# S5's output products in banks of their own behind the first product of the DeltaNet inverse, and four modulation tiles moved

## The diff under test

S5's output products leave the ring: they go to banks 0 to 3, behind `l`, with their own counts (`s5_sum`, `s5_copied`; these also take over the two counts of S5's chunk inputs, so that S5's outputs are the counts 5 to 8). `l` moves ahead of them on TensorE, and its drain on VectorE ahead of six modulation tiles. Two of those tiles stood ahead of `dec` and two ahead of `LT` before; two stood where they are now. The tiles 6 and 7 stay where they were. `Da` and `X`, which `l` fills, move to other places in SBUF, over parts of `raw[0]` and `wlo[0]`; the next load to `raw[0]` gets a wait for `d8t`. Lines that only rename the counts are left out.

```diff
-GDN_STAGES = [("gr",), ("kt", "vt"), ("lt",), ("at",), ("y",), ("l",),
+GDN_STAGES = [("gr",), ("kt", "vt"), ("lt",), ("at",), ("l",),
...
-        Da, DaT, Db, DbT, X = (diagonal(n, o) for n, o in (("Da", 120), ("DaT", 104), ("Db", 136),
-                                                           ("DbT", 144), ("X", 128)))
+        Da, DaT, Db, DbT, X = (diagonal(n, o) for n, o in (("Da", 20), ("DaT", 104), ("Db", 136),
+                                                           ("DbT", 144), ("X", 52)))
...
             for t in range(8):
                 ada0_tile(4, t)
+            sp.wait_ge(s5_copied, 8)
             for i in range(SC):
-                if i == 0:
-                    for q in range(4):
-                        wait_drained(sp, "y", q)
                 sp.dma_start(y_dram[i].rearrange("(g h) c -> h g c", h=GH),
                              u_rows[i * GH:(i + 1) * GH, :, :]).then_inc(y_out, 16)
...
+            sp.wait_ge(gdn_done, GDN_AT[("d8t", NH - 1)] + 1)
             for s in range(2):
                 load_slot(12 + s, s, cols(hy_w_out[0], 256 * s)(s))
...
+            for hd in range(NH):
+                wait_drained(pe, "lt", hd)
+                pair("l", hd, lt_block, eye_block)
+
             pe.wait_ge(scan_done, 1)
             pe.wait_ge(m_done, 16 * (SC - 1))
-            slots = [gp("y", n) for n in range(4)]
-            for q, _, _ in slots:
-                pe.wait_ge(drained[q % 4], q // 4)
+            pe.wait_ge(block_free, B_Z + 4)
 
             def lanes(r):
-                for n, (_, b, _) in enumerate(slots):
+                for n in range(4):
                     i, par = 8 * (n // 2) + r, n % 2
-                    yield bank[b][:, r * NC:], slice(64 * par, 64 * par + 64), i, 2 * i + par
+                    yield bank[n][:, r * NC:], slice(64 * par, 64 * par + 64), i, 2 * i + par
...
                     if r == 7:
-                        last.then_inc(gdn_done, 1)
-            for hd in range(NH):
-                wait_drained(pe, "lt", hd)
-                pair("l", hd, lt_block, eye_block)
+                        last.then_inc(s5_sum, 1)
...
                 mul_pair("x1", hd, DbT, X)
                 if hd == 0:
-                    pe.wait_ge(block_free, B_Z + 4)
+                    pe.wait_ge(s5_copied, 8)
                     pe.wait_ge(ada_used, 24)
...
             for n in range(4):
-                q, b, _ = gp("y", n)
-                act.wait_ge(gdn_done, q + 1)
+                act.wait_ge(s5_sum, 5 + n)
                 act.activation(u_pair[:, 8 * (n // 2):8 * (n // 2) + 8, n % 2, :],
-                               bank[b].rearrange("p (g c) -> p g c", c=NC), ACT.Copy).then_inc(drained[q % 4], 1)
+                               bank[n].rearrange("p (g c) -> p g c", c=NC), ACT.Copy).then_inc(s5_copied, 1)
...
             mod_parts(1, 2)
-            for t in range(2):
-                ada0_tile(4, t)
...
                 dve.tensor_copy(k_tok[:, hd, :, :], src).then_inc(free, 1)
-            for t in range(2, 4):
-                ada0_tile(4, t)
             for hd in range(NH):
                 src, free = product("lt", hd)
...
                 TTO(attnT[:, hd, :, :], src, dec[:, hd, :, :], MUL).then_inc(free, 1)
-            for t in range(4, 6):
+            for hd in range(NH):
+                src, free = pair("l", hd)
+                TTO(Da[:, hd, :, :], src, each(strict_lower), MUL).then_inc(free, 1)
+                wait_drained(dve, "l", hd)
+                TTO(X[:, hd, :, :], each(eye), Da[:, hd, :, :], SUB).then_inc(x0_done, 1)
+
+            for t in range(6):
                 ada0_tile(4, t)
             for hd in range(NH):
                 wait_drained(dve, "gr", hd)
...
             dve.wait_ge(scan_done, 1)
             dve.memset(sq_sum[:, :], 0.0).then_inc(sq_added, 8)
-
...
-            for hd in range(NH):
-                src, free = pair("l", hd)
-                TTO(Da[:, hd, :, :], src, each(strict_lower), MUL).then_inc(free, 1)
-                wait_drained(dve, "l", hd)
-                TTO(X[:, hd, :, :], each(eye), Da[:, hd, :, :], SUB).then_inc(x0_done, 1)
```

More of the change, by code:

```diff
@@ L265, in trunk @@
             "m_zeroed", "taps_summed", "taps_ready", "m_ready"))
-        u_out, u_in, p_sum, p_done, scan_done = (sem(n) for n in (
-            "u_stored", "u_rows_loaded", "chunk_inputs_summed", "chunk_inputs_ready",
+        u_out, u_in, s5_sum, s5_copied, scan_done = (sem(n) for n in (
+            "u_stored", "u_rows_loaded", "s5_banks_summed", "s5_banks_copied",
             "states_ready"))
-        y_out, y_in, skip_in, skip_done = (sem(n) for n in (
+        y_out, y_in, skip_in, skis5_copied = (sem(n) for n in (
             "y_stored", "y_loaded", "s5_skip_loaded", "s5_skip_added"))
@@ L407, in _ @@
             sp.wait_ge(k_done, 8)
-            sp.wait_ge(skip_done, 1)
+            sp.wait_ge(skis5_copied, 1)
             for j in range(1, SC):
@@ L699, in _ @@
                                              u_rows[:, 2 * i + par, :], start=True, stop=True)
-                    last.then_inc(p_sum, 1)
+                    last.then_inc(s5_sum, 1)
             def squares_summed(w_, heads):
@@ L717, in taps @@
                 pe.wait_ge(both_done, 1)
-                pe.wait_ge(p_done, 4)
+                pe.wait_ge(s5_copied, 4)
                 pe.wait_ge(block_free, B_QKV + 6)
@@ L1432, in _ @@
             for q in range(4):
-                act.wait_ge(p_sum, q + 1)
+                act.wait_ge(s5_sum, q + 1)
                 dst = (s_re, s_im)[q // 2]
                 act.activation(dst[:, 8 * (q % 2):8 * (q % 2) + 8, :],
-                               bank[4 + q].rearrange("p (i c) -> p i c", c=NC), ACT.Copy).then_inc(p_done, 1)
+                               bank[4 + q].rearrange("p (i c) -> p i c", c=NC), ACT.Copy).then_inc(s5_copied, 1)
             qkv(1)
@@ L1992, in _ @@
             step(TTO(skip[:, :, :], skip[:, :, :], ident[0:GH, 0:GH].unsqueeze(1).to_broadcast([GH, G, GH]), MUL))
-            TTO(m_in[0:GH, :, 0:GH], m_in[0:GH, :, 0:GH], skip[:, :, :], ADD).then_inc(skip_done, 1)
-            dve.wait_ge(skip_done, 1)
+            TTO(m_in[0:GH, :, 0:GH], m_in[0:GH, :, 0:GH], skip[:, :, :], ADD).then_inc(skis5_copied, 1)
+            dve.wait_ge(skis5_copied, 1)
             for r in range(1, 4):
@@ L2070, in _ @@
                 TTO(X[:, hd, :, :], each(eye), Da[:, hd, :, :], SUB).then_inc(x0_done, 1)
+            for t in range(6):
+                ada0_tile(4, t)
+            for hd in range(NH):
+                wait_drained(dve, "gr", hd)
+                TTO(qdT[:, hd, :, :], qdT[:, hd, :, :], cq[:, hd, :, :], MUL).then_inc(qd_done, 1)
+            lo(10, 0, 1024)
+            lo(11, 1, 1024)
+            for t in range(6, 8):
+                ada0_tile(4, t)
+            dve.wait_ge(scan_done, 1)
+            dve.memset(sq_sum[:, :], 0.0).then_inc(sq_added, 8)
             def onto(name, dst, op):
@@ L2439, in _ @@
                 step(pool.tensor_tensor(di, di, q_t[:, 0:n, :], ADD))
-            pool.wait_ge(p_done, 4)
+            pool.wait_ge(s5_copied, 4)
             pool.memset(m_in[:, :, :], 0.0).then_inc(m_zero, 1)
```

## The computation

```python
for i in range(DEPTH):
    mod = (silu(c) @ ada_w[i] + ada_b[i])[:, None, :]
    sh_m, sc_m, gt_m, sh_f, sc_f, gt_f = jnp.split(mod, 6, axis=-1)
    hn = rms_norm(h, norm_mix_w[i]) * (1.0 + sc_m) + sh_m
    y = even_mixer(hn, ...) if i % 2 == 0 else odd_mixer(hn, ...)
    h = h + gt_m * y
    hn = rms_norm(h, norm_ffn_w[i]) * (1.0 + sc_f) + sh_f
    h = h + gt_f * swiglu(hn, ffn_w_in[i], ffn_w_out[i])

# gated DeltaNet, per chunk of 64 and head
lower = jnp.where(strict, jnp.einsum('bhnid,bhnjd->bhnij', k_beta, k) * decay, 0.0)
lhs = lower + jnp.eye(CHUNK)
sol = lax.linalg.triangular_solve(lhs, rhs, left_side=True, lower=True, unit_diagonal=True)
attn = jnp.einsum('bhnid,bhnjd->bhnij', q, k) * decay
# S5
_, _, xr, xi = lax.associative_scan(combine, (a_re, a_im, bu_re, bu_im), axis=0)
y = einsum('lbgp,ghp->blgh', xr, c_re) - einsum('lbgp,ghp->blgh', xi, c_im) + d_skip * uf
y = gelu(y); y = y * sigmoid(y @ glu_w + glu_b)
```

## Where the time went without the edit

| | before |
|---|---|
| time, median of 3 runs | 1372.81 us (1372.78 to 1372.87) |
| the profiled execution's own time | 1370.22 us |
| its span, first to last instruction | 1368.6 us |
| TensorE (PE) busy | 1311.2 us, 96% |
| VectorE (DVE) busy | 725.9 us, 53% |
| ScalarE (ACT) busy | 508.0 us, 37% |
| GpSimd (POOL) busy | 137.6 us, 10% |
| share of TensorE in the chain that ended last | 89% |
| mean granted TensorE clock | 0.981 |

### Profiler output for the unedited kernel

How to read it: one execution, slowest core, us unless ns; L and a number is a source line. 1 busy time by engine, 2 the same in 40 slices (tenths; PEclk the granted TensorE clock), 3 DMA queues, 4 the chain that set the end, 5 groups by cost and what they waited for, 6 DMA issues and landing times.

```text
span 1368.6 us, 18749 instructions
## 1 busy us (share of the span) xinstructions
PE 1311.2 (96%) x7439; PEld 1090.5 (80%) x7439; DVE 725.9 (53%) x838; ACT 508.0 (37%) x596; POOL 137.6 (10%) x225
## 2 busy tenths in 40 slices
PE   5899999899899999999999999999899999999997
PEld 3588888888778888888787888887688888888886
DVE  4789767486756633446635365465553333333343
ACT  6454642353422221222323276565432321222232
POOL 6007986000000000000000000000000000000000
PEclk9999999999899999999998999999899999999999
DMA  9494553306267642447422222111333323433122
GB/s 316 144 153 153 177 132 88 99 17 230 61 216 245 222 138 75 118 140 245 152 77 92 94 77 70 61 47 54 93 92 92 92 69 92 121 107 102 57 83 75
DMA packets 201546, 163.24 MB, mean 119 GB/s; under 512 B 25422, under 2 KB 191531, under 8 KB 199435
## 3 DMA queue, kind: packets, MB, share of 16 engines
q1 hardware_dynamic: 198256, 136.24, 34.6%
q0 software_dynamic: 2720, 25.99, 5.2%
q10 hardware_dynamic: 506, 0.12, 0.0%
HBM read 157.21 MB, written 4.19 MB: 118 GB/s over the span
## 4 chain that ended last, share of the span: by engine, by line
PE 89%; DVE 4%; ACT 2%; SPq 2%; issue 2%; DMA 1%; DVEq 0%; ACTq 0%
PE banks L489 26%; PE banks L490 25%; PE banks L491 25%; PE banks L785 2%; PE banks L1148 1%; DMA ada_first<-in_ada_w_dram 1%; PE banks L1110 1%; PE banks L495 1%; SPq L376 1%; SPq L350 1%; PE banks L833 1%; PE banks L707 0%; PE banks L775 0%; PE banks L562 0%; PE banks L836 0%
## 5 line engine op out<-in xcount | busy, mean ns | idle before, releaser
L489 PE MATMUL banks<-hn_hi,whi 128*128 128x512 f32 x992 | 393.4, 397 | 11.0 <-DVE hn_lo L1801 7.4
L490 PE MATMUL banks<-hn_lo,whi 128*128 128x512 f32 x992 | 389.7, 393 | 0.0
L491 PE MATMUL banks<-hn_hi,wlo 128*128 128x512 f32 x992 | 389.6, 393 | 0.0
L1779 DVE TENSOR_TENSOR wlo<-raw,whi 128x2048 fp32r<-128x2048 f32 (+3 forms) x110 | 234.1, 2129 | 125.7 <-ACT whi L1332 60.0
L1332 ACT ACTIVATE whi<-raw 128x2048 fp32r<-128x2048 f32 (+1 forms) x66 | 123.1, 1866 | 314.9 <-PE banks L491 314.8
L489 PEld LDWEIGHTS banks<-hn_hi,whi 128*128 128x128 f32 x992 | 188.7, 190 | 51.3 <-issue 11.7
L491 PEld LDWEIGHTS banks<-hn_hi,wlo 128*128 128x128 f32 x992 | 188.4, 190 | 40.0
L490 PEld LDWEIGHTS banks<-hn_lo,whi 128*128 128x128 f32 x992 | 188.7, 190 | 38.1
L489 PE MATMUL banks<-ff_hi,whi 128*128 128x512 f32 x416 | 165.7, 398 | 2.4 <-DVE ada_acc L2197 1.6
L491 PE MATMUL banks<-ff_hi,wlo 128*128 128x512 f32 x416 | 162.2, 390 | 0.0
L490 PE MATMUL banks<-ff_lo,whi 128*128 128x512 f32 x416 | 162.0, 390 | 0.0
(11 more groups left out here) (470 smaller groups left out, 1625.1 us busy)
## 6 DMA issues: line engine op xcount, KB each, us to landing
raw<-in_ffn_w_in_dram SPq DMA_DIRECT2D x88, 512.0 KB, 4.9
ada_in<-in_ada_w_dram POOLq DMA_DIRECT2D x16, 1536.0 KB, 6.3
ada_in<-in_ada_w_dram SPq DMA_DIRECT2D x24, 512.0 KB, 4.3
raw<-in_ffn_w_out_dram SPq DMA_DIRECT2D x32, 384.0 KB, 3.8
raw<-in_sb_w_in_dram SPq DMA_DIRECT2D x24, 512.0 KB, 4.1
raw<-in_hy_w_in_dram SPq DMA_DIRECT2D x20, 512.0 KB, 6.2
raw<-in_ffn_w_out_dram SPq DMA_DIRECT2D x32, 320.0 KB, 3.4
ada_first<-in_ada_w_dram SPq DMA_DIRECT2D x8, 1024.0 KB, 15.4
```

Source lines behind the costliest of these rows:

```text
L489: pe.matmul(o, lh, rh, start=first, stop=False)
L490: pe.matmul(o, lh, rl, start=False, stop=False)
L491: return pe.matmul(o, ll, rh, start=False, stop=last)
L1779: TTO(wlo[s][:, 0:width], raw[s][:, 0:width], whi[s][:, 0:width].bitcast(F32), SUB)\
```

## Timing with the edit

About level: a run takes 0.31% more time than it did.

The changed kernel takes 1377.49 us (median of 9 executions, 1376.01 to 1380.99), against 1372.87 us of the kernel before (9 executions in turn with it). The ratio is 1.0031 (95% interval 1.002 to 1.0041): 4.6 us slower. The profiled execution took 1377.96 us itself, with a span of 1376.4 us; that of before took 1370.22 us.

The account below looks back on a forecast made before the run. TensorE was taken to bound the kernel, waiting in a chain up to x1; columns 2.5 to 3 us later and 1 us for slow matmuls were summed to plus 4 us, giving 1376.8 us, range 1371.5 to 1380.0.

Parts of the forecast that it names:

- TensorE gains: TensorE's chain up to x1: S5 ends about 1 us sooner, l's 2.15 us no longer behind it, x1 ready near 233 us.
- VectorE loses: VectorE's six tiles behind l: two waits of about 2.9 us, six end near 228.6 us, last two tiles at 239.8.
- The columns start 2.5 to 3 us later: Modulation columns in x1, and VectorE's additions to X behind them, start about 2.5 to 3 us later than before.
- TensorE stands still for about 6 us: TensorE, ready for x1 near 233 us, idles about 6 us because its columns wait for all 24 modulation tiles.
- the slow clock behind it costs 1 us: Matmuls after the pause: 1 us added, since before the FFN they took 0.63 us where the mean is 0.39.
- The other side: Loads land early, VectorE doesn't wait, its row ends near 234 us, x1 starts 3 us sooner: 1370 us; faster 0.12.

## Afterwards

### Why the prediction was right

The forecast was 1376.8 us, 4 us slower; measured were 1377.49 us, 4.6 us more than before. The way to it held, but two of its terms were off, in opposite directions, so that the number came this near is partly luck.

The main cause is that moving the four modulation tiles put six of them into one row on VectorE, with only two load buffers. VectorE waited 5.94 us for loads there, finished its 24th tile at 241.15 us, and TensorE, which sums the tiles' columns inside the inverse's first turn `x1`, stood still for 6.04 us. Behind that pause its granted clock was 0.53 of full speed from 241 to 254 us, where it was 1.00 before. This was taken apart on the chip: with the four tiles put back where they were, and all else as changed, the kernel took 1371.55 us; with the four tiles moved and nothing else changed it took 1376.54 us; and with six of the loads left out, so that VectorE scaled two loaded tiles again, 1371.83 us.

Point by point:

- *TensorE gains: S5 and the inverse's first turn come sooner.* Right. `d2`, the first product of the inverse, began 35.76 us after the first DeltaNet product instead of 39.40, and `x1` began 4.8 us ahead of the time at which its first columns ran before. Left to itself this part is worth little in the end: with S5 moved and the tiles back in their places the kernel took 1371.55 us against 1372.91.
- *VectorE loses: two waits of about 2.9 us for loads, the row's end near 239.8 us.* Right in sum: four waits, 5.94 us together, and an end at 241.15 us in an execution that was 2.00 us late already ahead of the rearranged stretch.
- *The columns start 2.5 to 3 us later.* A little too much: 46.70 us after the first DeltaNet product against 44.77, so 1.9 us.
- *TensorE stands still for about 6 us, and the slow clock behind it costs 1 us.* The pause was right, 6.04 us. This is the term that was mis-sized: from the first columns to the inverse's second turn `x2` it took 12.95 us instead of 7.76, so 5.2 us. I took the size from the FFN behind a norm, where slow products follow a pause too; here, through the stages `x1` and `d4`, the clock stayed low for nearly all of 241 to 254 us.
- *What the sum left out:* some of it comes back. Gaps on TensorE that the profile puts down to nothing it shows (its "issue") fell from 1.19 + 1.57 us to 1.04 us, and from `x2` to the GLU it took 17.52 us instead of 19.63. So up to the GLU it is 1.9 + 5.2 - 2.1 = 5.0 us in the traces, against 4.6 us for the whole in the medians. These two agree only roughly, since the profiled execution of before was itself 2.65 us faster than its median. The forecast of 4 us came near because the lateness was taken too large and the clock too small, with nothing for what comes back.
- *The other side: without waits for loads, 1370 us.* It was well placed: without those loads the columns started 3.6 us sooner than before, where 3 us were named, and the kernel took 1371.83 us, a ratio to before of 0.9985 (0.9971 to 0.9998).

That the idle TensorE with its slow clock, and not the lateness of the columns, is the larger part was shown by filling the pause. With 26 products that nobody reads, 6.07 us long, between the first `x1` and the columns, the columns started as late as in the changed kernel, the clock was 1.00 from 241 to 254 us, and the kernel took 1372.89 us, a ratio to before of 1.0 (0.9987 to 1.0014). With the late tiles still there, nothing of the loss is left that the interval can tell from zero; it leaves room for 1.9 us at most. The mean granted clock of the span points the same way: it was 0.976 in the 9 executions of the changed kernel, 0.980 in 52 of the kernel before, and 0.981 in the 12 with 26 products; as an estimate, 0.004 of 1376 us are 5.5 us. This mean doesn't rank the kernels by itself: it was 0.980 with 48 such products in the pause, at 1378.15 us, where the columns came 4.7 us later still, and 0.979 without the loads, at 1371.83 us.

The Trainium skill, "TensorE: Matmul & The Clock Gate", section "HAM oscillation — how this bites in real kernels", describes just this: TensorE waits between groups of products, its clock is throttled, and the next group starts cold at half rate. The trace agrees on the fall (0.53 behind the pause of 6.04 us); that the clock also fell here without such a pause is told below.

What stays open is where in the execution the filled pause wins its time. In the one profile of each, the kernel with 26 products reached `x2` 4.9 us sooner than the changed kernel, counted from the first DeltaNet product, but the GLU only 1.5 us sooner; from there to the end it took 2.2 us less. In that later part the changed kernel's clock was low once more, 0.72 between 288 and 300 us, where it was 1.00 before and with 26 products. It was low there too with the tiles moved alone (0.73) and with the four tiles put back (0.79), so this second fall doesn't need the long pause in `x1`. Whether the first fall makes the second likelier wasn't tried.

### What to carry to other kernels

Work that is moved off a critical path takes its loads with it: tiles that stood apart had hidden their loads (4.4 us in the median) behind other work, and in one row with two buffers they waited 5.94 us for them. And a pause of the matmul engine is to be priced twice, by its lateness and by the slow products behind it, with the second taken from the stage that follows the pause: here 1.9 us of lateness came with 5.2 us of slow clock, of which 2.1 us came back further on. Whether the clock is the cause can be tried cheaply, by filling the pause with products that nobody reads, once the length of one such product has been measured.

### What the runs showed that I had not expected

- The clock doesn't need a long pause to fall. With the four tiles put back TensorE waited at most 0.28 us between S5's products and the columns, and yet `d4`'s first products behind the columns took 0.98 and 1.07 us instead of 0.68 and 0.63. With the tiles moved alone it happened too: TensorE was busy without a gap from 236.58 us on, its clock was 1.00 from 240.0 to 246.5 us and 0.56 from 246.5 to 250.4. What came just before, both times, was the stage with the one-column modulation products among 64 x 64 products. In the kernel before the clock stayed at 1.00 behind the same stage, so what decides isn't shown.
- TensorE's gaps without a releaser, between `x2` and the GLU, took 2.76 us before, 1.04 us in the changed kernel, 0.42 us with the tiles moved alone, and 2.5 to 3.3 us in the other kernels. Where they were that long, the granted clock from 254 to 272 us was 0.91, against 1.00 in the first three. What TensorE waits for there isn't shown by these traces.
- In the changed kernel the last two tiles took 4.05 us together beside GpSimd's products, while four earlier ones took 1.28 us each where GpSimd was idle. The Trainium skill, "GPSIMD Engine Reference", section "8. Key points", says that GpSimd shares its SBUF interfaces with VectorE and that they collide where a VectorE instruction has two SBUF inputs. These tiles have two (`ada_in` and `ada_acc`), and the trace agrees with the times above.
